# One-layer hybrid encoder on eight cores: another order of loads, and of ScalarE's work in the mixer

**Profiler page.** One profiled execution on the slowest core, in us unless ns is written; L12 is line 12 of the kernel. 1 busy time (PEld: TensorE's weight loads), 2 busy tenths in 40 slices (PEclk: granted clock), 3 DMA queues, 4 the chain that ended last, 5 costly groups with the idle time before them and its releaser, 6 DMA issues.

```text
span 1056.0 us, 13589 instructions; the slowest of 8 cores (1047.7 to 1056.0 us)
## 1 busy us (share of the span) xinstructions
PE 1023.8 (97%) x4813; PEld 845.8 (80%) x4813; DVE 796.8 (75%) x1067; ACT 546.9 (52%) x849; POOL 192.8 (18%) x164
## 2 busy tenths in 40 slices
PE   7999999999999999999999999999979999999997
PEld 5888888888888888887888888898767889778775
DVE  6876766766766776676778788887987937999797
ACT  7543343333333333344434475655465746688686
POOL 2603211220220220220000000036244423000000
PEclk9999999999999999999999999999999999999999
DMA  7133423424323332589886665794245399999993
GB/s 220 23 90 110 130 80 95 135 70 118 119 90 103 111 114 76 167 224 285 261 265 207 192 218 151 206 253 156 68 129 166 124 218 311 323 320 320 323 322 118
DMA packets 128036, 185.10 MB, mean 175 GB/s; under 512 B 8827, under 2 KB 65201, under 8 KB 127970
## 3 DMA queue, kind: packets, MB, share of 16 engines
q1 hardware_dynamic: 119522, 153.98, 48.9%
q0 software_dynamic: 8448, 30.27, 8.9%
HBM read 159.31 MB, written 24.90 MB: 174 GB/s over the span
## 4 chain that ended last, share of the span: by engine, by line
PE 81%; DVE 7%; DMA 6%; ACT 4%; issue 2%; SPq 0%; DVEq 0%; ACTq 0%
PE acc L472 25%; PE acc L474 25%; PE acc L473 25%; DMA w_raw<-ffn_w 4%; DVE w_lo L458 3%; DMA down_raw<-ffn_w 2%; ACT w_hi L454 1%; PE acc L791 1%; PE acc L1787 1%; DVE keys L1620 1%; PE acc L1781 1%; PE acc L2323 1%; DMA w_raw<-w_in 1%; ACT junk L1291 1%; PE acc L1885 0%
## 5 line engine op out<-in xcount | busy, mean ns | idle before, releaser
L458 DVE TENSOR_TENSOR w_lo<-w_raw,w_hi 128x1024 fp32r<-128x1024 f32 x135 | 173.5, 1309 | 45.8 <-ACT w_hi L454 44.2
L454 ACT ACTIVATE w_hi<-w_raw 128x1024 fp32r<-128x1024 f32 x150 | 156.4, 1057 | 81.5 <-PE acc L474 45.7
L472 PE MATMUL acc<-S_hi,item_hi 128*128 128x512 f32 x336 | 130.7, 389 | 0.0
L473 PE MATMUL acc<-S_lo,item_hi 128*128 128x512 f32 x336 | 130.7, 389 | 0.0
L474 PE MATMUL acc<-S_hi,item_lo 128*128 128x512 f32 x336 | 130.7, 389 | 0.0
L472 PE MATMUL acc<-item_hi 128*128 128x512 f32 x308 | 121.1, 393 | 2.6 <-DVE item_lo L911 2.6
L474 PE MATMUL acc<-item_hi,item_lo 128*128 128x512 f32 x308 | 120.6, 392 | 0.0
L473 PE MATMUL acc<-item_lo,item_hi 128*128 128x512 f32 x308 | 120.4, 391 | 0.0
L911 DVE TENSOR_TENSOR item_lo<-item_f,item_hi 128x512 fp32r<-128x512 f32 x85 | 74.5, 877 | 58.7 <-ACT item_hi L896 58.7
L472 PE MATMUL acc<-A_hi,item_hi 128*128 128x512 f32 x284 | 112.1, 395 | 0.7 <-DVE A_lo L709 0.7
L474 PE MATMUL acc<-A_hi,item_lo 128*128 128x512 f32 x284 | 111.3, 392 | 0.0
(11 more groups left out here) (366 smaller groups left out, 2104.8 us busy)
## 6 DMA issues: line engine op xcount, KB each, us to landing
w_raw<-ffn_w SPq DMA_DIRECT2D x66, 512.0 KB, 14.3
w_raw<-w_in SPq DMA_DIRECT2D x46, 512.0 KB, 6.2
quarter<-ffn_w SPq DMA_DIRECT2D x88, 256.0 KB, 4.0
down_raw<-ffn_w SPq DMA_DIRECT2D x88, 256.0 KB, 5.5
down_raw<-hid_dram SPq DMA_DIRECT2D x77, 256.0 KB, 4.6
hid_dram<-hid_sum POOLq DMA_DIRECT2D x11, 1024.0 KB, 5.8
hid_dram<-hid_f POOLq DMA_DIRECT2D x11, 512.0 KB, 3.2
x_in<-x SPq DMA_DIRECT2D x8, 512.0 KB, 10.2
```

What stands on the lines that cost most here:

```text
L454: nc.scalar.activation(w_hi[:, b % SPLIT, :], w_raw[raw_slot(b)][:, :], ACT.Copy).then_inc(whi_ready, 1)
L458: nc.vector.tensor_tensor(w_lo[:, b % SPLIT, :], w_raw[raw_slot(b)][:, :], w_hi[:, b % SPLIT, :].bitcast(F32), ALU.subtract).then_inc(wlo_ ...
L472: nc.tensor.matmul(acc, a_hi, b_hi, start=first, stop=False, skip_group_check=more)
L473: nc.tensor.matmul(acc, a_hi, b_lo, start=False, stop=False, skip_group_check=more)
```

**Timings so far.**

| what | value |
|---|---|
| time, median of 3 runs | 1059.22 us (1059.11 to 1061.18) |
| the profiled execution: its own time, and its span | 1057.79 us, 1056.0 us |
| the eight cores' spans in it | 1047.7 to 1056.0 us |
| PE, PEld busy | 1023.8 us (97%), 845.8 us (80%) |
| DVE, ACT, POOL busy | 796.8, 546.9, 192.8 us |
| DMA | 185.10 MB, mean 175 GB/s |
| PE busy in 40 us from 760 on | 33.57 us |
| ScalarE's table load of the mixer's exponentials | 1.28 us, at 765.92 us |

**Computes.**

```python
h = x
h = h + 0.5 * rms_norm(swiglu(rms_norm(h, ffn1_norm_pre), ffn1_w1, ffn1_w2), ffn1_norm_post)
u = rms_norm(h, mix_norm_pre)
z = u @ w_in     # attention q/k/v, mLSTM q/k/v/output gate/gates, merge gates
a = windowed_gqa(rope(q), rope(k), v, sink) @ w_branch_attn          # |i - j| <= 128
m = mlstm_bidirectional(silu(conv(q, k)), v, gates) ... @ w_branch_mlstm
h = h + rms_norm((sigmoid(g_a) * a + sigmoid(g_m) * m) @ w_out, mix_norm_post)
h = h + 0.5 * rms_norm(swiglu(rms_norm(h, ffn2_norm_pre), ffn2_w1, ffn2_w2), ffn2_norm_post)
h = h + rms_norm((p @ w_ple) * sigmoid(rms_norm(h, ple_norm_pre) @ w_ple_gate), ple_norm_post)
```

**Modification.** The broadcasts of `gain_a` and `gain_b` wait for step 44 of the down projection. The last reload of x is issued after stream blocks 5 and 6 instead of ahead of them. The eight u blocks get buffers of their own (with counts of other semaphores, `once_in`) and wait for the mLSTM's denominators (`den_done`) instead of a place in the ring; three blocks of the stream behind them (B_WV + 5 to 7) are issued ahead of B_WV. In ScalarE's program, the table for Exp is loaded by a small activation ahead of the gate copies, the fourth key copy goes behind the second exponential, and one split each goes behind the first, fourth and sixth; TensorE's gate products 4 to 7 move to between later exponentials.

```diff
--- before.py
+++ after.py
@@ -107,7 +107,12 @@
 POOL_LO_MERGE = ()
 POOL_LO = POOL_LO_NORM + POOL_LO_SIG + POOL_LO_MERGE
 RAW, RAW_MORE, RAW_LAST = 5, 8, 2
-B_MORE, B_LAST = B_UT, B_WM + 4
+B_MORE, B_LAST = B_WV, B_WM + 4
+
+ONCE = B_WV - B_UT
+
+LOADS = list(range(1, B_WV)) + list(range(B_WV + RAW, B_WV + RAW + 3))
+LOADS += [b for b in range(B_WV, B_END) if b not in LOADS]
 
 
 
@@ -230,7 +235,8 @@
         w_hi = at("w_hi", 152, [P, SPLIT, 1024], F32R)
         w_lo = at("w_lo", 168, [P, SPLIT, 1024], F32R)
         w_raw = [at(f"w_raw{n}", kb, [P, 1024]) for n, kb in enumerate((184, 192, 196, 200, 188))] + \
-                [at(f"w_raw{RAW + n}", kb, [P, 1024]) for n, kb in enumerate((108, 112, 116, 120, 124, 132, 140, 144, 60, 64))]
+                [at(f"w_raw{RAW + n}", kb, [P, 1024]) for n, kb in enumerate((140, 144, 132, 124, 116, 120, 112, 108, 60, 64,
+                                                                                                  0, 4, 16, 20, 8, 12, 24, 28))]
 
         ident = at("ident", 204, [P, P])
         ident_r = at("ident_r", 204.5, [P, P], F32R)
@@ -383,8 +389,10 @@
 
         def raw_slot(b):
 
+            if b < B_UT:
+                return b % RAW
             if b < B_MORE:
-                return b % RAW
+                return RAW + RAW_MORE + RAW_LAST + b - B_UT
             if b < B_LAST:
                 return (b - B_MORE) % (RAW + RAW_MORE)
             n = (b - B_LAST) % (RAW + RAW_MORE + RAW_LAST)
@@ -427,7 +435,7 @@
             src = stream[b]
             nk, n = src.shape[1], src.shape[2]
             sp.dma_start(w_raw[raw_slot(b)][:, 0:nk * n].rearrange("p (k n) -> p k n", k=nk), src
-                         ).then_inc(raw_loaded[raw_slot(b)], 16)
+                         ).then_inc(raw_in(b)[0], 16)
 
         def split_done(b):
 
@@ -437,6 +445,9 @@
 
         def raw_in(b):
             slot = raw_slot(b)
+            if B_UT <= b < B_WV:
+                signal, counted = once_in[b - B_UT]
+                return signal, counted + 16
             before = 0
             if slot >= RAW + RAW_MORE:
                 before = 1
@@ -514,6 +525,9 @@
          qpad_done, qconv_step, qfeat_ready) = sems(
             "q_left kv_left zq_left rot_made q_roped k_roped q_turned k_turned qst_zero qst_ready attk_ready "
             "qpad_done qconv_step qfeat_ready")
+
+        once_in = ((quarter_in[0], 16 * (UNITS + 1)),) + tuple((x, 16 * (UNITS + 2)) for x in quarter_in[1:]) + (
+            (silu_done, 2 * UNITS), (prod_done, 2 * UNITS), (f1_lo, ITEMS_ALL), (f1_hi, ITEMS_ALL))
         bias_zero, gate_zeroed, row_act, row_dve, key_left, pad_done, conv_step, keys_ready = sems(
             "bias_zero gate_zeroed row_act row_dve key_left pad_done conv_step keys_ready")
         arg_done, exp_done, s_done, a_made, den_done, den_dve, r_hi, r_done, p_made, p_sum, phi_ready, plo_ready = sems(
@@ -1259,6 +1273,8 @@
         STREAM_BEFORE = 66
 
         VECS_BEHIND = 50
+
+        ROWS_BEHIND = 44
         MIX_ACT = {58: (("first", 0),), 59: (("first", 1),), 61: (("second", 0),), 62: (("second", 1),), 63: (("first", 2),),
                    64: (("first", 3),), 67: (("second", 2),), 68: (("second", 3),), 71: (("keep", 0),), 72: (("keep", 1),),
                    74: (("split", 0),), 75: (("keep", 2),), 76: (("keep", 3), ("split", 1))}
@@ -2587,6 +2603,7 @@
             pool.dma_start(rope[:, :, :, :].rearrange("p b s n -> p (b s n)"), table("rope")).then_inc(small_in, 16)
             for g in range(GROUPS):
                 hidden_pool(pool, g)
+            pool.wait_ge(*step_done(ROWS_BEHIND))
             pool.dma_start(gain_a[:, :], row("ffn1_norm_post")).then_inc(gains_in, 16)
             pool.dma_start(gain_b[:, :], row("mix_norm_pre")).then_inc(gains_in, 16)
             mix_norm_pool(pool)
@@ -2646,11 +2663,13 @@
             for b in range(5, NB):
                 load_x(b)
             ffn1_sp(sp)
-            for b in range(1, B_END):
-                if b == RAW:
+            for b in LOADS:
+                if b == RAW + 2:
                     stage(sp, NB - 1)
-                if b == B_UT:
-                    load(sp, b, [(spilled, 16 * NB)])
+                if B_UT <= b < B_WV:
+                    load(sp, b, [(spilled, 16 * NB), (den_done, 1)])
+                elif B_WV + RAW <= b < B_WV + RAW + 3:
+                    load(sp, b, [(den_dve, 5)])
                 elif b >= B_LAST and not raw_users(b):
 
                     load(sp, b, [consumed(B_UT + KD - 1)])
@@ -2722,15 +2741,17 @@
             splits(B_SIG + 1)
             key_silu(act, 1)
             keys_left(act, 2)
+            warm(ACT.Exp)
             splits(B_SIG + 3)
-            keys_left(act, 3)
             gates_parts_act(act)
-            splits(B_SIG + 5)
+            splits(B_SIG + 4)
             own_max_exp(act)
 
             def between(v):
-                if v in (2, 5):
-                    splits(B_SIG + {2: 6, 5: 7}[v])
+                if v == 1:
+                    keys_left(act, 3)
+                if v in (0, 3, 5):
+                    splits(B_SIG + {0: 5, 3: 6, 5: 7}[v])
                 elif v == 4:
                     sig_keep(act, 0)
             weights_act(act, between)
@@ -2910,7 +2931,7 @@
                 sig_pe(pe, m)
 
             def between(v):
-                for m in {2: (4,), 4: (5,), 6: (6,), 8: (7,)}.get(v, ()):
+                for m in {4: (4,), 6: (5,), 8: (6, 7)}.get(v, ()):
                     sig_pe(pe, m)
             weights_pe(pe, between)
             scores_pe(pe)
```

**Outcome.** Run time went down by 0.79%.

The changed kernel took 1051.67 and 1050.26 us; two further executions (1192.03 and 1077.17 us) had one die at a lower granted clock and stand outside the comparison, as such executions do for every kernel below. Against 1059.16 us, the median of four executions before, the ratio is 0.9921, 95% interval 0.9905 to 0.9937: 8.4 us off (1059.16 x 0.0079), with 6.7 to 10.1 us as the interval.

The account below looks back on a forecast made before the run. The prediction took TensorE, busy 97% of the span, to bound the kernel. Its four terms, 3.5, 0.7, 1.8 and 2 us, summed to 8.0 us off, so 1051 us, between 1046.5 and 1056.5, with 0.87 for faster.

Parts of the forecast that it names:

- The second FFN's stream: Second FFN: weight ring drains; issuing u blocks and three more earlier puts the stream up to 17 us ahead; 2 us off.
- The learned rows off the start of the down projection: Start of down projection: without the two rows landing beside a weight quarter's load, TensorE's stand and lower clock give 3.5 us.
- The last reload of x behind two weight blocks: Between 680 and 700 us: stream blocks 5 and 6 no longer wait behind x; half of 1.3 us idle, 0.7 us.
- ScalarE's order in the mixer: Mixer: exponentials lose a table load, key copy and split ahead; their 2.3 us wait mostly goes, keys' wait stays; 1.8 us.
- The other side: Mixer: later fourth key copy delays convolution and scores, fillers misplaced; with row and x collision at step 44, 1062 us; slower 0.06.

**Why the prediction was right.**

The time forecast, 1051 us, lies between the two times measured (1051.67 and 1050.26 us), but the terms of its sum did not hold as well: one was far too small, one should have been nothing, and one was twice too large. The direction was understood; that the total came out so close is luck, since the errors cancelled.

The main cause of the outcome is that the stream of weights is kept ahead of the second FFN. The blocks of the normalised activations have buffers of their own, so the weights behind them are issued 17 us earlier in the program, and the DMA engines move 246 GB/s instead of 141 from 800 to 850 us, while they have little else to do. With that part alone the kernel took 1056.35 us against 1062.96 us on the same chip, ratio 0.9937 (0.9919 to 0.9954): 6.7 us, where the whole change is worth 8.4. Before, the slowest core took 111.4 us between the transposes on either side of the second FFN; with the change every core takes 105.4 to 105.5 us. The first weight block of that FFN was issued 16.8 us ahead of its first transpose on that slowest core, and is issued 22.3 to 22.4 us ahead on every core now. Whether the buffers of their own or the three blocks issued ahead do this was not taken apart.

- **The second FFN's stream, forecast 2 us: mechanism right, size wrong, measured 6.7 us (4.9 to 8.6).** The failing step was the price. It was taken from TensorE's waits for late splits, "part of 6.9 us", and only 3.5 of those 6.9 us lie in that stage at all. In the records a matmul that waits shortly behind another counts as busy. The number of matmuls tells more: in the second 50 us of the second FFN the slowest core started 223 of them before and 250 after. Those 27 are an estimated 5.0 to 5.9 us (at 0.19 to 0.22 us each, 25 us over 135 or 115), near the 6.0 us that this core took longer over the FFN than with the change. The supply was known: 320 GB/s give a block in 1.6 us where six matmuls need 1.3 to 1.4 us. The lead was put at up to 17 us; on the slowest core 5.6 us of it reached the second FFN (22.4 us of lead instead of 16.8), and the FFN became 6.0 us shorter.
- **The learned rows off the start of the down projection, forecast 3.5 us: mechanism right, size twice too large, measured 1.8 us (0.5 to 3.1).** With nothing changed but these two loads, put behind step 44 of the down projection, TensorE's idle time at 484 us was gone on every core, and the lower clock with it. The core that had stood there was up to 3.9 us behind the foremost at the end of that projection. But the slowest core of that run, 3.2 us ahead of the slowest of before at its first mixer transpose, was 1.6 us ahead at its last and 0.5 us behind at the second FFN: half was lost where the last reload of x holds up the weights, and which waits took the rest was not taken apart. The forecast added the term as if nothing behind it could take it back.
- **The last reload of x behind two weight blocks, forecast 0.7 us: right in mechanism, its size not resolved.** With this one reload moved alone the kernel took 1062.45 us against 1062.96 on the same chip, a ratio of 0.9993 (0.9979 to 1.0006), 0.7 us in the middle. Its stall disappeared from the trace on all cores (57.5 to 57.6 us between first and last mixer transposes, up to 60.6 before).
- **ScalarE's order in the mixer, forecast 1.8 us: wrong.** With the new order alone the kernel took 1059.68 us against 1060.07, ratio 1.0008 (0.9989 to 1.0027). The step that failed was reading TensorE's wait for the first exponentials as time on the path. The exponentials do come earlier, nine argument matmuls in 9.4 us instead of 13.2, but the scores behind them need the convolved keys from VectorE, and that chain takes 16.4 us in both kernels. From the first argument to the last denominator it is 34.2 to 34.4 us with the new order alone and 34.3 to 35.0 without it. In the profile of the whole change the slowest core did worse there, 35.7 us, at 0.91 of the clock. The forecast counted on "the keys now come later" only to keep their wait, and not as the bound of the whole stretch.
- **The other side, a fourth key copy that delays its convolution:** in the trace the copy runs at 763.2 us and VectorE takes it up at 768.4 us, so it delayed nothing.

The four ratios multiply to 0.9983 x 0.9993 x 0.9937 x 1.0008 = 0.9921, the ratio of the whole, so there is no sign of a fifth effect; the intervals are too wide to exclude one of a microsecond or two.

**What to carry to other kernels.**

When the last stage of a kernel uses its weights faster than the DMA delivers them, look for transfers that hold the ring in a stage where the engines are half idle; here the lead gained at 800 to 850 us was worth more from 975 us on than any wait next to the change. Read the lead at the entry of that stage, from the issue of its first block to its first use: 16.8 us on the slowest core before, 22.4 us after. Price such starvation by the number of matmuls in stretches that start at the same place of the program, or by the busy time of the weight loads, not by the busy time of the matmuls. A wait that ends on one engine is worth something only if nothing else ends soon behind it. A lead of 3.2 us at one point can be gone 280 us later; whether the stall of the learned rows pays more once the stream is mended was not resolved: with the stream ahead, the ratio was 0.9928 with the rows moved too and 0.9933 with the rows left where they were.

**What the runs showed of the hardware.**

- **One core of each two neighbours was late.** In the kernel before TensorE's idle time near 484 us was on cores 0, 2, 4 and 6 and on none of the others, with the same program and the same bytes; with nothing but the load queue changed it was on 1, 3, 5 and 7; with nothing but the last reload of x moved, the first mixer transpose was late (642.7 to 644.1 us against 639.1 to 640.7) on 0, 2, 4 and 6. The Trainium skill, "HBM Reference", section "Specifications (TRN2)", says that the two cores of a pair share the bandwidth of one memory domain, with about 358 GB/s for each when both stream. Here a core whose DMA engines were busy throughout moved 320 to 328 GB/s over 50 us, less than that figure, and the measurement decides. That sharing makes one core of a pair late was not tested.
- **The same transfer took twice as long in a crowded stretch.** On the slowest core, which is core 4 before and core 6 after: the later of two learned rows, 512 KB, took 15.3 us to land while the down projection's first operands were loading (DMA engines 0.94 to 0.99 busy), and 6.8 us at step 44 (0.83 busy).
- **The granted clock fell further in the mixer on some cores, with other waits there.** In 760 to 800 us it was 1.00 on cores 0, 2, 3 and 4 of before and 0.96 on the other four; after, 0.91 on cores 1, 3 and 6 and 0.96 on the other five. On core 6 of after, TensorE was busy 3.16 of the 5 us from 760 on, and the next 5 us were granted 0.66 of the full clock, so part of them ran at 1.2 instead of 2.4 GHz. The three cores with 0.91 took 35.6 to 35.7 us from the first argument to the last denominator, the five others 34.0 to 34.3. With the mixer's order changed alone no core fell to 0.91: seven were granted 0.96 and one 1.00.
- **A table load of ScalarE cost its own 1.28 us and no more.** In the kernel before it began at 765.92 us and the next activation at 767.21. The Trainium skill, "ScalarE: Activation LUTs", section "What ACT_TABLE_LOAD costs", gives 1283 ns for the load, which agrees, and 1380 ns of drain beside it, of which these rows show nothing (the activation ahead of the load ended at 765.90 us); here the measurement decides.
